# Order of the first eight tiles: rows ahead of the mLSTM weights, attention keys and values ahead of the first mLSTM product

**Profiler page.** The page is one execution under the profiler, slowest core; times in us unless marked ns, Lnnn a source line. Parts: engine busy times, 40 slices in busy tenths (PEclk is TensorE's granted clock), DMA queues, the critical chain, the costliest instruction groups (busy, mean ns, idle before and its releaser), DMA issues. The chain is left out here.

```text
span 1742.8 us, 27020 instructions; the slowest of 8 cores (1730.8 to 1742.8 us)
## 1 busy us (share of the span) xinstructions
PE 1491.5 (86%) x9462; PEld 770.0 (44%) x9559; DVE 971.1 (56%) x1484; ACT 763.4 (44%) x1250; POOL 180.9 (10%) x185
## 2 busy tenths in 40 slices
PE   1389999999999999699999999958889999567966
PEld 1245555555555555364444454412234444443432
DVE  2153443544444432235589898878889930476744
ACT  2233332424333220004567666658887777320213
POOL 1000000000000000000000222200031111243040
PEclk9789999999999999799999999979999999558989
DMA  8962222142222114542233453140036100793252
GB/s 193 190 151 59 70 75 84 52 117 63 80 68 77 36 30 118 101 73 44 42 61 73 90 117 86 63 132 1 1 58 137 25 1 1 121 221 111 97 131 89
DMA packets 72261, 145.42 MB, mean 83 GB/s; under 512 B 29961, under 2 KB 47529, under 8 KB 63158
## 3 DMA queue, kind: packets, MB, share of 16 engines
q0 software_dynamic: 11616, 49.94, 17.7%
q1 hardware_dynamic: 60514, 93.75, 17.4%
HBM read 163.41 MB, written 30.20 MB: 111 GB/s over the span
## 5 line engine op out<-in xcount | busy, mean ns | idle before, releaser
L1013 ACT ACTIVATE ar<-ps 128x1024 bf16<-128x1024 f32 x252 | 257.3, 1025 | 193.1 <-PE ps L991 191.0
L1167 PE MATMUL ps<-big 128*128 128x352 bf16 (+1 forms) x1920 | 315.5, 309 | 0.1
L497 PE MATMUL ps<-W_mv,hT 128*128 128x512 bf16 x985 | 237.5, 394 | 2.2 <-issue 0.2
L1167 PEld LDWEIGHTS ps<-big 128*128 128x128 bf16 x1920 | 170.1, 97 | 129.7 <-issue 57.7
L1062 DVE TENSOR_SCALAR_CACHE_REDUCE ar<-ar,TH 128x4096 bf16<-128x4096 f32 (+2 forms) x54 | 203.4, 3766 | 4.6
L1345 ACT ACTIVATE ar<-ps 128x512 bf16<-128x512 f32 x288 | 171.6, 597 | 70.7 <-PE ps L1312 67.5
L497 PEld LDWEIGHTS ps<-W_mv,hT 128*128 128x128 bf16 x1024 | 103.5, 102 | 117.0 <-issue 16.8
L991 PE MATMUL ps<-KIT,ar 64*128 64x512 bf16 x576 | 113.7, 391 | 24.2 <-ACT ar L1013 23.1
L1311 PE MATMUL ps<-QT,big 128*128 128x512 bf16 x288 | 110.6, 384 | 17.0 <-PEq L1100 13.6
L792 DVE SCALAR_TENSOR_TENSOR big<-big,ssq 128x2048 bf16<-128x2048 f32 (+1 forms) x33 | 77.4, 2345 | 78.0 <-ACT ssq L676 64.8
L497 PE MATMUL ps<-W_mk,hT 128*128 128x512 bf16 x503 | 113.9, 379 | 0.5
(11 more groups left out here) (404 smaller groups left out, 1988.8 us busy)
## 6 DMA issues: line engine op xcount, KB each, us to landing
big<-xk SPq DMA_DIRECT2D x32, 1024.0 KB, 7.6
big<-w_own POOLq DMA_DIRECT2D x40, 512.0 KB, 5.6
ar<-xk SPq DMA_DIRECT2D x6, 1024.0 KB, 7.8
y_out<-ar SPq DMA_DIRECT2D x6, 1024.0 KB, 3.9
W_mv<-w_mv POOLq DMA_DIRECT2D x2, 2048.0 KB, 21.0
scr_h<-hT SPq DMA_DIRECT2D x8, 512.0 KB, 4.5
big<-scr_h SPq DMA_DIRECT2D x4, 1024.0 KB, 12.3
ar<-scr_m SPq DMA_DIRECT2D x16, 256.0 KB, 3.9
```

Source lines behind the costliest of these rows:

```text
L497: ins = e.matmul(out, lhsT=hT[:, c, hslot(s), :], rhs=wt[:, c, :], start=(c == 0), stop=(c == NCH - 1))
L1013: relu_a.then_inc(e.activation(Rb[:, R % 8, :, :], PS[:, b:b + 2, :], AF.Relu))
L1167: ins = e.matmul(bank_of(job)[:, 0:n], lhsT=Wu[:, u % NWU, c, :], rhs=hT2[:, c, t0:t0 + n], start=(c == 0), stop=(c == NCH - 1))
```

**Starting point.**

| | us |
|---|---|
| time, median of 3 runs | 1742.17 |
| lowest, highest | 1741.58, 1769.43 |
| profiled execution | 1744.37 |
| its span, core 2 (slowest) | 1742.8 |
| spans of the 8 cores | 1730.8 to 1742.8 |
| TensorE busy | 1491.5 (86%) |
| VectorE, ScalarE busy | 971.1 (56%), 763.4 (44%) |
| mean DMA rate over the span | 83 GB/s |

**Reference program.**

```python
h = rmsnorm(x, norm_w)
(aq, ak, av, iq, ik, iw, az, mq, mk, mv, mi, mf, mo, mz) = jnp.split(h @ w_in, split_points, axis=-1)
# attention group: top-k of indexer scores (iq, ik, iw), then attention over the chosen ak, av
# mLSTM group, chunk by chunk of the sequence:
b = jnp.cumsum(lf, axis=-1)
h_ml = (a * (C q) + s v) / den
C_new = a_end * C + sum_s w_s v_s k_s
n_new = a_end * n + sum_s w_s k_s
# returned too: k_prompt (ak), v_prompt (av), idxk_prompt (ik), C_prompt, n_prompt, m_prompt
y = rmsnorm(x + concat([att * silu(az), norm(h_ml) * sigmoid(mo) * silu(mz)]) @ w_out)
```

**Modification.** Rows: SyncE issues the loads of positions 0 to 8 (eight tiles and the decode rows) ahead of its first store, where it issued seven, and GpSimd issues the mLSTM weights when seven positions have been normalised (before: the first after three, the rest after four). Work: index keys and gates of group 0, the keys of groups 0 and 1 and the values of tiles 0 to 7 are computed between the transposes of tiles 4 to 7 and ahead of the first mLSTM product. In the loop, tiles 0 to 7 have no V any more, group 1 no K; the transposes start again with tile 8, at s = 4. PSUM banks, evictions and stores follow the same order. ScalarE and VectorE evict group 0's KIG ahead of the normalisation of position 6, where before it stood behind. The functions `gate_rows`, `key_rows`, `value_rows`, `gates_in`, `keys_out`, `values_out`, `store_k` and `store_v` hold the code that stood in the loops.

```diff
@@ -321,18 +321,21 @@
             JBH = (PBH[2], PBH[3], PBH[4])
 
             def job_order():
-                out = []
+                out = [("KIG", 0), ("K", 0), ("K", 1)] + [("V", s) for s in range(4)] + [("K", 2), ("K", 3)] + [("V", s) for s in range(4, 8)]
                 for s in range(NT + 1):
                     t, k = s // 4, s % 4
-                    if k == 0:
+                    if k == 0 and t > 0:
                         if s < NT:
-                            out += [("KIG", t), ("K", 2 * t)]
-                        if t > 0:
-                            out.append(("S", t - 1))
-                        if s < NT:
+                            out.append(("KIG", t))
+                            if t > 1:
+                                out.append(("K", 2 * t))
+                        out.append(("S", t - 1))
+                        if 1 < t < NG:
                             out.append(("K", 2 * t + 1))
+                    if 8 <= s < NT:
+                        out.append(("V", s))
                     if s < NT:
-                        out += [("V", s), ("MV", 2 * s)]
+                        out.append(("MV", 2 * s))
                     if k == 0 and t > 0:
                         out.append(("HT", t - 1))
                     if s < NT:
@@ -376,28 +379,43 @@
                     nw_in.then_inc(e.dma_start(out=nw_bc, in_=norm_w.partition_broadcast(128)), 16)
                     load(1)
                     v_in.then_inc(e.dma_start(out=Bc[:], in_=valid.partition_broadcast(4)), 16)
-                    for p in range(2, 7):
+
+                    def store_k(t):
+                        w.wait_ge(ka_w, 4 * (t + 1))
+                        st_k.then_inc(e.dma_start(out=scrK[:, :, t * 512:(t + 1) * 512], in_=kst[:]), 16)
+                        st_ko.then_inc(e.dma_start(out=k_out[:, :, t * 128:(t + 1) * 128], in_=ko[:]), 16)
+
+                    def store_v(s):
+                        w.wait_ge(v_w, v_done(s))
+                        st_v[s % 4].then_inc(e.dma_start(out=scrV[s], in_=vst[:, s % 4, :]), 16)
+                        if s % 4 == 3:
+                            st_vo.then_inc(e.dma_start(out=v_out[s // 4 * 128:(s // 4 + 1) * 128, :], in_=vo[:]), 16)
+
+                    for p in range(2, 9):
                         load(p)
+                    store_k(0)
+                    for s in range(4):
+                        store_v(s)
                     store_rows(3)
+                    store_k(1)
+                    for s in range(4, 8):
+                        store_v(s)
                     for s in range(NT):
                         t, k = s // 4, s % 4
-                        if s + 7 <= NT:
+                        if 2 <= s and s + 7 <= NT:
                             load(s + 7)
                         if k == 0:
-                            w.wait_ge(ka_w, 4 * (t + 1))
-                            st_k.then_inc(e.dma_start(out=scrK[:, :, t * 512:(t + 1) * 512], in_=kst[:]), 16)
-                            st_ko.then_inc(e.dma_start(out=k_out[:, :, t * 128:(t + 1) * 128], in_=ko[:]), 16)
+                            if t > 1:
+                                store_k(t)
                             w.wait_ge(kit_w, 4 * (t + 1))
                             st_ki.then_inc(e.dma_start(out=ki_out[:, t * 128:(t + 1) * 128], in_=kio[:]), 16)
                             if t > 0:
                                 w.wait_ge(ht_w, t)
                                 st_m2.then_inc(e.dma_start(out=scrM[:, :, (t - 1) * 128:t * 128], in_=HTs[:]), 16)
-                        w.wait_ge(v_w, v_done(s))
-                        st_v[s % 4].then_inc(e.dma_start(out=scrV[s], in_=vst[:, s % 4, :]), 16)
-                        if k == 3:
-                            st_vo.then_inc(e.dma_start(out=v_out[t * 128:(t + 1) * 128, :], in_=vo[:]), 16)
-                            if s + 4 < NT:
-                                store_rows(s + 4)
+                        if s >= 8:
+                            store_v(s)
+                        if k == 3 and s + 4 < NT:
+                            store_rows(s + 4)
                         if s == 4:
                             w.wait_ge(ds_w, 2)
                             ds_o.then_inc(e.dma_start(out=ks_out, in_=srow[:, 0:256]), 16)
@@ -429,9 +447,8 @@
                     w_in["k"].then_inc(e.dma_start(out=W_k, in_=w_k), 16)
                     w.wait_ge(hbf_w, 2)
                     w_in["v"].then_inc(e.dma_start(out=W_v, in_=w_v), 16)
-                    w.wait_ge(hbf_w, 3)
+                    w.wait_ge(hbf_w, 7)
                     w_in["mv0"].then_inc(e.dma_start(out=W_mv[:, 0, :, :], in_=w_mv[0]), 16)
-                    w.wait_ge(hbf_w, 4)
                     w_in["mv1"].then_inc(e.dma_start(out=W_mv[:, 1, :, :], in_=w_mv[1]), 16)
                     w_in["mk"].then_inc(e.dma_start(out=W_mk[:], in_=w_mk), 16)
                     w_in["mq"].then_inc(e.dma_start(out=W_mq[:], in_=w_mq), 16)
@@ -589,40 +606,62 @@
                             ins = e.matmul(b[96:100, :], lhsT=hTs[:, c, :], rhs=W_mq[:, c, :], **st)
                         ds_mm.then_inc(ins)
 
+                    def gate_rows(t):
+                        b = JB[bank(("KIG", t))]
+                        w.wait_ge(hTa, 4 * t + 4)
+                        w.wait_ge(hTd, 4 * t + 4)
+                        w.wait_ge(w_in["kig"], 16)
+                        kig_mm.then_inc(group_feat(t, b[0:100, :], W_kig, 0, 100))
+
+                    def key_rows(t, kvh):
+                        b = JB[bank(("K", 2 * t + kvh))]
+                        w.wait_ge(hTa, 4 * t + 4)
+                        w.wait_ge(hTd, 4 * t + 4)
+                        w.wait_ge(w_in["k"], 16)
+                        k_mm.then_inc(group_feat(t, b, W_k, 128 * kvh, 128 * kvh + 128))
+
+                    def value_rows(s):
+                        b = JB[bank(("V", s))]
+                        w.wait_ge(w_in["v"], 16)
+                        v_mm.then_inc(tok(s, b[:, 0:256], W_v))
+
                     for T in range(4):
                         turn(T)
+                    gate_rows(0)
+                    turn_decode()
+                    turn(4)
+                    key_rows(0, 0)
+                    turn(5)
+                    key_rows(0, 1)
+                    value_rows(0)
+                    turn(6)
+                    value_rows(1)
+                    turn(7)
+                    value_rows(2)
+                    value_rows(3)
+                    key_rows(1, 0)
+                    key_rows(1, 1)
+                    for s in range(4, 8):
+                        value_rows(s)
                     for s in range(NT + 1):
                         t, k = s // 4, s % 4
                         live = s < NT
-                        if 0 < s and s + 4 < NT:
+                        if s > 4 and s + 4 < NT:
                             turn(s + 4)
-                        if k == 0:
+                        if k == 0 and t > 0:
                             if live:
-                                b = JB[bank(("KIG", t))]
-                                w.wait_ge(hTa, s + 4)
-                                w.wait_ge(hTd, s + 4)
-                                w.wait_ge(w_in["kig"], 16)
-                                kig_mm.then_inc(group_feat(t, b[0:100, :], W_kig, 0, 100))
-                            if t > 0:
-                                own_kt(t - 1)
-                            if live:
-                                b = JB[bank(("K", 2 * t))]
-                                w.wait_ge(w_in["k"], 16)
-                                k_mm.then_inc(group_feat(t, b, W_k, 0, 128))
-                            if t > 0:
-                                own_s(t - 1)
-                            if live:
-                                b = JB[bank(("K", 2 * t + 1))]
-                                k_mm.then_inc(group_feat(t, b, W_k, 128, 256))
-                            if t > 0:
-                                own_h(t - 1)
-                            else:
-                                turn_decode()
-                                turn(4)
-                        if live:
-                            b = JB[bank(("V", s))]
-                            w.wait_ge(w_in["v"], 16)
-                            v_mm.then_inc(tok(s, b[:, 0:256], W_v))
+                                gate_rows(t)
+                            own_kt(t - 1)
+                            if t == 1:
+                                turn(s + 4)
+                            elif live:
+                                key_rows(t, 0)
+                            own_s(t - 1)
+                            if t > 1 and live:
+                                key_rows(t, 1)
+                            own_h(t - 1)
+                        if 8 <= s and live:
+                            value_rows(s)
                         if s > 0:
```

(105 more changed lines are left out.)

**Estimate beforehand.** Transfers bound the kernel ahead of the first mLSTM product, TensorE behind it. 23.8 us removed, less a 15 us later first product, left 9; lost gap filling took some 8, leaving about 1 us gain: 1741 us, 1731 to 1750.

**Effect.** The kernel now needs 1.6% more time.

The kernel takes 1772.88 us (median; 1770.83 at the lowest) against 1744.13 us of the kernel before in the same comparison: 1.0161 times as long, 95% interval 1.0133 to 1.0189, some 28 us slower. Each of the two medians includes one execution in a slower state of the chip (1795.61 and 1769.43 us); the ratio leaves these out, and the four other executions of the kernel after took 1768.61 to 1774.55 us, median 1771.0. The profiled execution took 1771.21 us, its slowest core, 0, 1769.7 us; the other cores 1757.9 to 1767.4 us. In all eight cores TensorE has one new wait in the stage that the change touches, 29.9 to 34.4 us long, always at the same line (L514, for ScalarE's `ko`).

The account below looks back on a forecast made before the run.

Parts of the forecast that it names:

- what the moved work waits for when it runs early: Behind the eighth tile's transpose: two key and six value projections priced at 7.2 + 11.5 us, a few us more at lower clock.
- The rival, the weights' later arrival: Theory B of the follow-up experiments, early part: mLSTM weights 25 us later set the time, 1772 us; no chance given.
- The start of the weights: Early part: mLSTM weights, issued after seven normalisations instead of three, start near 66 us.
- The eighth tile's arrival: Early part: its rows share engines with the weights and land near 84 us; first mLSTM product near 113 us, 15 us later.
- What was moved: Dense part from 97.6 us: seven value projections, two key projections and three transposes leave, 13.4 + 7.2 + 3.2 = 23.8 us.
- What the moved work had covered: State update at three steps and second group's boundary: gaps lose their filling, some 8 us in all.
- Nothing behind the stage overtook it: Behind the stage: all stages follow in order, so the shift passes to the kernel's end.

**Why the prediction was wrong.**

The prediction was 1741 us (1731 to 1750), level with before; the kernel takes 1772.88 us, against 1744.13 us before. It is 28 us slower because keys and values that are computed early have to wait, before they can leave PSUM, for stores that run beside the mLSTM weights: TensorE stands still for 31.68 us.

**The step that failed: what the moved work waits for when it runs early.** The forecast priced the second group's key projections and the six value projections behind the eighth tile's transpose at their own time on TensorE, 7.2 + 11.5 us. It did not ask what their evictions wait for. ScalarE copies keys and values into staging buffers, single ones for keys (`kst`, `ko`), four slots and a single one for values (`vst`, `vo`), and each must be stored before it is filled again. Before the change the second group's keys were evicted at 175.23 us, 75 us after the first group's stores had been issued, and no such wait shows. After it the second group's keys came at 86.88 us, 13 us after the first group's stores had been issued. Those had fallen in with the 8 MB of mLSTM weights and took 32.5 and 52.0 us to land, against 4.5 and 4.2 us of the same stores later; the last of the weights landed at 126.5 us, the second store at 126.7. TensorE stood still for 31.68 us and went on at 127.16 us.

**That the wait for the stores is the cause, and the whole of it, is shown.** With the second group's keys in buffers of their own TensorE stood still for 30.04 us all the same, now for the value stores, and the kernel took 1765.0 us. With the keys and values in buffers of their own it took 1742.84 us, 1.0002 times the kernel before (0.9988 to 1.0017): the loss vanished, though the weights came as late and the stores landed as late (51.8 us) as in the kernel after. The two waits hide one behind the other, as the last of the key stores and the value stores behind it land when the weights have come (with the first wait gone 126.2, 126.5 and 126.0 us): without the first wait the kernel took 6 us less than the kernel after (1771.0 us), without both 28 us less. That the weights are what makes the stores slow is read from the landing times; no run has the early stores without the weights beside them.

**The rival, the weights' later arrival, is small by itself.** The last of them landed at 126.5 us instead of 101 us, 25 us later, which is close to the measured loss and would have made a convincing story. Yet the kernel before with only the weights issued later took 1752.46 us, 1.0042 times as long (1.0029 to 1.0056), about 7 us more, though its key stores were slow too (31.5 and 55.5 us). Most of the delay was slack: before, the key weights landed at 89.0 us and were first used at 107.65. The forecast had no term for it: it took the eighth tile, not a weight, as what ends the early part.

**The start of the weights: right.** They were expected near 66 us and were issued from 67.1 us.

**The eighth tile's arrival: wrong the other way.** Its rows were expected near 84 us, 18 us after the issue, as rows beside the weights had taken 13 to 31 us before. They had landed by 75.17 us, when ScalarE took them up without a wait, at most 8.6 us after the issue at 66.6 us: the weights were issued half a microsecond later and had a whole tile's rows ahead of them. With keys and values in buffers of their own the first mLSTM value product started at 99.60 us, not near 113 us. Behind it stood the key weights instead, which the forecast had not: in that kernel they landed at 113.7 us, and the first mLSTM key product started at 113.87 us, 6.2 us later than before (107.65 us).

**What was moved: right in kind, 2 us too long.** Seven value projections, two key projections and three transposes left the dense part, 23.8 us by the durations of their rows (1.91, 3.6 and 1.06 us each). A row's duration reaches into the next one's start, though: from start to start they take 1.74, 3.46 and 0.90 us, 21.8 us together.

**What the moved work had covered: right in kind, a little short.** Eight us were allowed for gaps that lose their filling. The waits of TensorE of the first 320 us in the kernel after (total, times, longest; the waits on stores and rows left out):

```profile
PE ps L568 <- DVE hn L982: 4.4, 2, 2.2
PE ps L529 <- DVE Cst L969: 4.2, 1, 4.2
PE ps L529 <- DVE Kp L994: 3.4, 4, 1.3
PE ps L561 <- DVE Sm L921: 2.6, 1, 2.6
...
PE ps L545 <- ACT KpT L789: 2.1, 1, 2.1
PE ps L561 <- ACT hraw L802: 2.0, 3, 1.2
PE ps L529 <- ACT hraw L802: 0.7, 2, 0.4
```

They sum to 19.4 us; the waits of this sort came to 9.8 us before (`hn` 4.4, `hraw` 2.9, `Cst` 2.2, `kio` 0.3), so 9.6 us were added.

**What the clock took: a term that was missing.** In the kernel with buffers of its own for keys and values the group boundary lies in this stretch:

```profile
180.00:200.00 20.00, 14.94 (x61) 6.69 (x62) 9.78 (x23) 7.78 (x24) 0.00 (x0) 0.68 0.07 17
```

The granted clock is 0.68 there, against 0.91 in the same stretch before, and two mLSTM value products take 5.62 and 5.30 us where before one of the two did (5.30 beside 3.40 us). From the first mLSTM key product to the transpose at the end of the second group (107.65 to 243.82 us before, 113.87 to 244.49 us in this kernel) the mean granted clock is 0.92 instead of 0.97, and TensorE is busy 114.24 us instead of 129.37: 15.1 us less, where 21.8 us of work had left. It waits 16.4 us instead of 6.1. So even without the store waits the moved work is used up: about 6 us by the later key weights, 10 us by lost fillings, and 6 to 7 us by products that take longer, which goes with the lower clock. That the sum comes out near zero, as forecast, is partly luck, since two of its terms were too long (the eighth tile, the moved work) and two were missing (the key weights, the clock).

**Nothing behind the stage overtook it: right.** At the end of the second group the kernel after is 27.4 us behind the kernel before (transpose at 271.20 against 243.82 us) and 26.9 us at the end of the spans (1769.7 against 1742.8 us).

**What to carry to other kernels.**

Work moved into an idle stretch takes its evictions and stores along. Before pulling the second use of a staging buffer forward, look for what frees that buffer, and price the store that does so by the traffic of the stretch it will then run in, not by its median of the calm stretches: here 4 us became 52, until the last weight had landed. Where several reused buffers are stored through the same congested queue, look at all of them together, as doubling one alone only shows the next wait: here 6 us came back with one, 28 us with both. And filling an idle stretch is free only as long as the transfer that ends it does not come later for it: here the key weights came 25 us later, of which 19 were slack.

**What the runs showed of the hardware that was not expected.**

- A small store beside a large casting load is slow by its count of packets, not by its bytes: the 0.2 MB that the stores' queue moved from 80 to 100 us took 193 packets, 3.5% of the engines' time, and went in turn with 192 packets of weights that took 94.6%. In the next 20 us the stores' packets were smaller (0.14 MB in 235), and it was one for one again (236 of weights).
- The second store issued beside the weights, `k_out`, landed with the last of them: 0.1 to 0.2 us behind it, in six cores of the kernel after and in the three other kernels that issue the weights late.
- The issue itself took long as well: with keys and values in buffers of their own, SyncE's issue of the second group's key store ran from 93.69 to 126.41 us (32.72 us; 0.52 us in the kernel after, once the weights had landed), and the row loads behind it went out only from 130.55 us. What holds it was not tested.
- The order of two nearly simultaneous issues counts for much: 1 MB of rows issued half a microsecond ahead of the weights had landed at most 8.6 us later, whereas rows issued while the weights ran took up to 30.7 us in the kernel before.
